# Tanh-GELU in one instruction, LayerNorm sums taken chunk by chunk, affine on ScalarE: a two-layer block on eight cores

**Profiler page.** How to read it: one execution, slowest core, us unless ns; L and a number is a source line. 1 busy time by engine, 2 the same in 40 slices (tenths; PEclk the granted TensorE clock), 3 DMA queues, 4 the chain that set the end, 5 groups by cost and what they waited for, 6 DMA issues and landing times.

```text
span 10812.6 us, 139957 instructions; the slowest of 8 cores (10778.6 to 10812.6 us)
## 1 busy us (share of the span) xinstructions
PE 8841.6 (82%) x47584; PEld 4296.2 (40%) x48288; DVE 3351.0 (31%) x5601; ACT 6031.9 (56%) x5720; POOL 0.2 (0%) x4
## 2 busy tenths in 40 slices
PE   6869788697886978879869697886978869788797
PEld 3424345243352433534334243352433524335343
DVE  3331343213423134221343213432134221342313
ACT  4555556455565555656545455564655645556565
POOL 0000000000000000000000000000000000000000
PEclk9989999898998989989989898998989989999899
DMA  7779775686746866358766686656867468673686
GB/s 220 224 223 295 235 237 188 222 295 228 241 141 225 296 235 238 129 199 293 246 227 226 222 295 233 240 189 224 293 223 252 142 222 295 231 243 112 217 293 229
DMA packets 405051, 2491.96 MB, mean 230 GB/s; under 512 B 46720, under 2 KB 63744, under 8 KB 116608
## 3 DMA queue, kind: packets, MB, share of 16 engines
q1 hardware_dynamic: 404352, 2482.95, 68.5%
HBM read 2449.22 MB, written 33.55 MB: 230 GB/s over the span
## 4 chain that ended last, share of the span: by engine, by line
PE 71%; DVE 12%; issue 7%; ACT 6%; DMA 2%; SPq 1%; DVEq 0%; ACTq 0%
PE mm L439 65%; ACT PT L794 2%; DVE tmp L498 2%; DMA stg<-wstream 2%; PE OS L769 2%; PE mm L446 2%; DVE tmp L497 1%; DVE R L499 1%; ACT wb L430 1%; PE S L783 1%; DVE tmp L461 1%; DVE tmp L458 1%; DVE tmp L664 1%; PE OS L771 1%; PE S L780 1%
## 5 line engine op out<-in xcount | busy, mean ns | idle before, releaser
L430 ACT ACTIVATE wb<-stg 128x2048 bf16<-128x2048 f32 x2248 | 4276.8, 1903 | 1886.8 <-PE mm L439 1183.7
L439 PE MATMUL mm<-XB,wb 128*128 128x512 bf16 x20016 | 4530.1, 381 | 495.9 <-ACT XB L503 341.0
L439 PEld LDWEIGHTS mm<-XB,wb 128*128 128x128 bf16 x20480 | 1971.8, 98 | 2974.8 <-issue 704.0
L439 PE MATMUL mm<-MIXF,wb 128*128 128x512 bf16 x10040 | 2220.6, 381 | 296.1 <-ACT wb L430 215.2
L439 PEld LDWEIGHTS mm<-MIXF,wb 128*128 128x128 bf16 x10240 | 1000.9, 98 | 1515.8 <-issue 326.6
L446 PE MATMUL mm<-wb,XB 128*128 128x128 bf16 x8192 | 505.7, 227 | 543.6 <-ACT wb L430 422.3
L836 DVE TENSOR_SCALAR tmp<-mm 128x512 f32<-128x512 f32 x512 | 354.0, 691 | 1514.7 <-PE mm L439 1514.7
L446 PEld LDWEIGHTS mm<-wb,XB 128*128 128x128 bf16 x8192 | 492.3, 102 | 556.1 <-issue 555.4
L794 ACT ACTIVATE PT<-S,cb_akey 128x256 bf16<-128x256 f32 x1152 | 520.0, 472 | 337.8 <-PE S L783 244.0
L439 PE MATMUL mm<-R,wb 128*128 128x512 bf16 x3040 | 692.7, 379 | 6.3 <-ACT wb L430 4.6
L837 ACT ACTIVATE MIXF<-tmp 128x512 bf16<-128x512 f32 x512 | 322.3, 629 | 656.6 <-DVE tmp L836 656.6
(11 more groups left out here) (102 smaller groups left out, 4195.4 us busy)
## 6 DMA issues: line engine op xcount, KB each, us to landing
stg<-wstream SPq DMA_DIRECT2D x2248, 1024.0 KB, 6.0
tmp<-xT SPq DMA_DIRECT2D x64, 256.0 KB, 6.0
R<-xT SPq DMA_DIRECT2D x64, 256.0 KB, 9.1
tmp<-wstream SPq DMA_DIRECT2D x128, 128.0 KB, 6.5
xscr<-R SPq DMA_DIRECT2D x64, 256.0 KB, 2.4
tmp<-xscr SPq DMA_DIRECT2D x64, 256.0 KB, 5.7
R<-xscr SPq DMA_DIRECT2D x64, 256.0 KB, 8.8
outT<-R SPq DMA_DIRECT2D x64, 256.0 KB, 3.1
```

The lines of the kernel that those rows point to most:

```text
L430: act(lambda e: e.activation(out=wb.t[:, 0:USZ], in_=sg.t[:, 0:USZ], func=AF.Identity), sg.a(), wb.a())
L439: pe(lambda e, kc=kc: e.matmul(psb.t[:], lhsT=wb.t[:, woff + kc * 128: woff + (kc + 1) * 128], rhs=act_fn(kc), start=(kc == 0), stop=(kc = ...
```

**Starting point.**

| what | value |
| --- | --- |
| time of the profiled execution | 10814.1 us |
| median of 2 runs (lowest, highest) | 11527.4 us (10814.1, 12240.7) |
| span of the profiled core | 10812.6 us |
| PE busy, share of the span | 8841.6 us, 82% |
| ACT busy, share | 6031.9 us, 56% |
| DVE busy, share | 3351.0 us, 31% |
| mean granted TensorE clock, core 2 | 0.937 |
| DMA rate over the span | 230 GB/s |
| chain that ended last: PE, DVE, issue, ACT, DMA | 71%, 12%, 7%, 6%, 2% |

**Computes.**

```python
def layer_norm(x, g, b):
    mu = jnp.mean(xf, axis=-1, keepdims=True)
    var = jnp.mean(jnp.square(xf - mu), axis=-1, keepdims=True)
    return ((xf - mu) * lax.rsqrt(var + LN_EPS)).astype(x.dtype) * g + b
...
for i in range(DEPTH):
    h = x @ w_in[i]
    z_a, z_b, z_q, z_k, z_v, z_g = jnp.split(h, splits, axis=-1)
    y_a = mixer_gmlp(z_a, ...)      # u, v = split(gelu(z_a)); v = layer_norm(v); u * (causal w_sp @ v + b_sp)
    y_b = mixer_pool(z_b, ...)
    y_c = mixer_moba(z_q, z_k, z_v) # block-sparse attention
    branch = jnp.einsum('bsnc,ncd->bsnd', ys, w_branch[i])
    gates = jax.nn.sigmoid(z_g).reshape(bsz, s, N_BRANCH, D_MODEL)
    mixed = jnp.sum(gates * branch, axis=2) @ w_out[i]
    x = layer_norm(ALPHA * x + mixed, ln1_g[i], ln1_b[i])
    ff = jnp.square(jax.nn.relu(x @ w_up[i])) @ w_down[i]
    ple = (p[i] @ w_ple[i]) * jax.nn.sigmoid(x @ w_ple_gate[i])
    x = layer_norm(ALPHA * x + ff + ple, ln2_g[i], ln2_b[i])
```

**Modification.** The GELU of gv and gu, before a copy, four VectorE operations and a sigmoid, becomes one activation that reads PSUM. The sums of each layer norm, before a loop of their own after the last chunk, are issued chunk by chunk: `ln_stats_chunk(dc)` stands right behind the update of R in the loops over `wo` and `pg`, and uses the two `S` PSUM banks. The last operation of the normalisation (times g, plus b) goes from VectorE to ScalarE; in layer norm 1 the bf16 copy is computed by ScalarE a second time from the same input.

```diff
--- before.py
+++ after.py
@@ -449,39 +449,31 @@
                                                     start=(kc == 0), stop=(kc == 15)),
                    wb.a() + xb.a(), psb.a(), inc=(tc == 3 and kc == 15))
 
-    GC = 1.5957691216057308
-
     def gelu_from_psum(psb, out_ap_fn, out_atoms, view3=False):
-        t1, _ = next_tmp()
-        t2, _ = next_tmp()
-        act(lambda e: e.activation(out=T(t1), in_=psb.t[:], func=AF.Identity), psb.a(), t1.a())
-        dve(lambda e: e.tensor_tensor(out=T(t2), in0=T(t1), in1=T(t1), op=ALU.mult), t1.a(), t2.a())
-        dve(lambda e: e.tensor_scalar(out=T(t2), in0=T(t2), scalar1=0.044715, scalar2=1.0, op0=ALU.mult, op1=ALU.add),
-            t2.a(), t2.a())
-        dve(lambda e: e.tensor_tensor(out=T(t2), in0=T(t2), in1=T(t1), op=ALU.mult), t1.a() + t2.a(), t2.a())
-        act(lambda e: e.activation(out=T(t2), in_=T(t2), func=AF.Sigmoid, scale=GC), t2.a(), t2.a())
         if view3:
-            dve(lambda e: e.tensor_tensor(out=out_ap_fn(), in0=T4(t2), in1=T4(t1), op=ALU.mult), t1.a() + t2.a(), out_atoms)
+            act(lambda e: e.activation(out=out_ap_fn(), in_=psb.t[:].rearrange("p (a b) -> p a b", a=4), func=AF.Gelu_apprx_tanh),
+                psb.a(), out_atoms)
         else:
-            dve(lambda e: e.tensor_tensor(out=out_ap_fn(), in0=T(t2), in1=T(t1), op=ALU.mult), t1.a() + t2.a(), out_atoms)
+            act(lambda e: e.activation(out=out_ap_fn(), in_=psb.t[:], func=AF.Gelu_apprx_tanh), psb.a(), out_atoms)
 
     ones_bf = cb["ones"]
 
     def mixf_f32(i):
         return MIXF.t[:, 2 * i:2 * i + 2, :].rearrange("p a b -> p (a b)").bitcast(F32)
 
+    def ln_stats_chunk(dc):
+        ps_sum, ps_sq = Sps[0], Sps[1]
+        t1, _ = next_tmp()
+        act(lambda e, t1=t1: e.activation(out=TB(t1), in_=R.t[:, dc, :], func=AF.Identity), R.a(dc), t1.a())
+        t2, _ = next_tmp()
+        act(lambda e, t2=t2: e.activation(out=TB(t2), in_=R.t[:, dc, :], func=AF.Square), R.a(dc), t2.a())
+        pe(lambda e, t1=t1: e.matmul(ps_sum.t[:], lhsT=ones_bf.t[:], rhs=TB(t1), start=(dc == 0), stop=(dc == 15)),
+           t1.a() + ones_bf.a(), ps_sum.a(), inc=True)
+        pe(lambda e, t2=t2: e.matmul(ps_sq.t[:], lhsT=ones_bf.t[:], rhs=TB(t2), start=(dc == 0), stop=(dc == 15)),
+           t2.a() + ones_bf.a(), ps_sq.a(), inc=True)
+
     def layer_norm_R(gk, bk, xb_out):
-        ps_sum = next_mm()
-        ps_sq = next_mm()
-        for dc in range(16):
-            t1, _ = next_tmp()
-            act(lambda e, dc=dc, t1=t1: e.activation(out=TB(t1), in_=R.t[:, dc, :], func=AF.Identity), R.a(dc), t1.a())
-            t2, _ = next_tmp()
-            act(lambda e, dc=dc, t2=t2: e.activation(out=TB(t2), in_=R.t[:, dc, :], func=AF.Square), R.a(dc), t2.a())
-            pe(lambda e, dc=dc, t1=t1: e.matmul(ps_sum.t[:], lhsT=ones_bf.t[:], rhs=TB(t1), start=(dc == 0), stop=(dc == 15)),
-               t1.a() + ones_bf.a(), ps_sum.a(), inc=True)
-            pe(lambda e, dc=dc, t2=t2: e.matmul(ps_sq.t[:], lhsT=ones_bf.t[:], rhs=TB(t2), start=(dc == 0), stop=(dc == 15)),
-               t2.a() + ones_bf.a(), ps_sq.a(), inc=True)
+        ps_sum, ps_sq = Sps[0], Sps[1]
         M, A, B = mixf_f32(0), mixf_f32(1), mixf_f32(2)
         Ma, Aa, Ba = MIXF.a(0, 2), MIXF.a(2, 4), MIXF.a(4, 6)
         dve(lambda e: e.tensor_scalar(out=M, in0=ps_sum.t[:], scalar1=1.0 / D, scalar2=None, op0=ALU.mult), ps_sum.a(), Ma)
@@ -496,11 +488,13 @@
             t1, _ = next_tmp()
             dve(lambda e, dc=dc, t1=t1: e.tensor_tensor(out=T(t1), in0=R.t[:, dc, :], in1=A, op=ALU.mult), R.a(dc) + Aa, t1.a())
             dve(lambda e, t1=t1: e.tensor_tensor(out=T(t1), in0=T(t1), in1=B, op=ALU.add), t1.a() + Ba, t1.a())
-            dve(lambda e, dc=dc, t1=t1: e.tensor_scalar(out=R.t[:, dc, :], in0=T(t1), scalar1=lcb[gk].t[:, dc:dc + 1],
-                                                        scalar2=lcb[bk].t[:, dc:dc + 1], op0=ALU.mult, op1=ALU.add),
+            act(lambda e, dc=dc, t1=t1: e.activation(out=R.t[:, dc, :], in_=T(t1), func=AF.Identity,
+                                                     scale=lcb[gk].t[:, dc:dc + 1], bias=lcb[bk].t[:, dc:dc + 1]),
                 t1.a() + lcb[gk].a() + lcb[bk].a(), R.a(dc))
             if xb_out is not None:
-                act(lambda e, dc=dc: e.activation(out=xb_out.t[:, dc, :], in_=R.t[:, dc, :], func=AF.Identity), R.a(dc), xb_out.a(dc))
+                act(lambda e, dc=dc, t1=t1: e.activation(out=xb_out.t[:, dc, :], in_=T(t1), func=AF.Identity,
+                                                         scale=lcb[gk].t[:, dc:dc + 1], bias=lcb[bk].t[:, dc:dc + 1]),
+                    t1.a() + lcb[gk].a() + lcb[bk].a(), xb_out.a(dc))
 
     def load_xbf(l, ti, xb):
         src = xT_d if l == 0 else scr_d
@@ -822,6 +816,7 @@
                 mm_f1(wb, 0, 16, mixact, MIXF.a(), psb)
                 dve(lambda e, dc=dc, psb=psb: e.scalar_tensor_tensor(out=R.t[:, dc, :], in0=R.t[:, dc, :], scalar=ALPHA, in1=psb.t[:],
                                                                      op0=ALU.mult, op1=ALU.add), R.a(dc) + psb.a(), R.a(dc))
+                ln_stats_chunk(dc)
             layer_norm_R("ln1g", "ln1b", xb1)
 
             if stop_stage == 8:
```

**Estimate beforehand.** TensorE was taken to set the pace in wo and pg. Interleave +58 us a tile, affine -18, GELU -19 and -3: +18, some +145 over eight tiles; with +40 for the clock, 10990 us, range 10840 to 11180.

**After the run.** The kernel now needs 3.3% more time.

The changed kernel is slower: the ratio to the kernel before is 1.033, 95% interval 1.030 to 1.037. It took 11179.7 to 11195.9 us in five executions (median 11188), the kernel before 10808.5 to 10814.1 us in three (median 10811), so about 375 us were lost; the ratio also counts a fourth execution of the kernel before, at 10880.0 us. The forecast was 10990 us, in a range that ended at 11180.

What follows compares the result with a forecast made beforehand.

Steps and rivals of the forecast that it cites:

- The length of TensorE's waits: In wo and pg, TensorE waits for its own unit's chain: 3.6 us a pg unit, 2.3 a wo unit.
- The tails saved: After wo and pg, the separate loop of sums, 16.8 us twice a tile, goes; some 4 us stay.
- The granted clock: In pg, part of the matmuls runs at 1.2 GHz: up to 15 us a tile, a third counted, +40 us.
- The affine on ScalarE: In both layer norms, VectorE's 2.05 us chain loses 0.55 us a chunk, 32 times: -18 us a tile.
- The GELU: In gv and gu, TensorE's wait for a cast goes: about -19 us a tile, -3 before the norm of v.
- The way to the other side: Stalls only 1.5 us in wo, 2.5 in pg: interleave costs 26 us a tile, rest returns 40; about 10700 us.

**Why the prediction was wrong.**

The forecast was 10990 us and the measured time 11180 to 11196, about 375 us above the kernel before where 180 had been forecast. The change was called most likely within 2%, and it came out 3.3% slower. In what follows, wo is the output product and pg the gate product; each has 16 units a tile, and a unit is one load of weights with its matmuls. Behind each unit one chunk is updated, whose two sums for the layer norm (over the chunk and over its square) are two more matmuls. The main cause of the slowdown is what was forecast: issuing the sums of each layer-norm chunk directly behind the update of that chunk. TensorE keeps program order, so the next unit's matmuls now wait for the whole path of the chunk through VectorE and ScalarE, which ran beside them before. With the sums put back into a loop of their own and nothing else altered, the kernel took 10447 to 10454 us instead of 11180 to 11196. So the interleave costs about 735 us, and the rest of the change gains 360. The mechanism was forecast; what failed was the size of its terms, above all what TensorE's waits would do to its clock.

- **The length of TensorE's waits (forecast 3.6 us a pg unit and 2.3 a wo unit): right in pg, a little short in wo.** At full clock a pg unit went from 3.88 to 7.62 us, +3.7, and a wo unit from 3.45 to 6.0, +2.55. From the update's start to the next unit it is 2.3 us in wo, as estimated, but before the change that unit had started a little ahead of the update.
- **The tails saved (the separate loops of sums, 16.8 us each, less what stays; the forecast's net of +58 us a tile takes off 28, where its own terms give 25.6 or 29.6): 26.8.** The path to the first operation on the mean shrank from 15.2 to 2.0 us in norm 1, counted from the last update, and from 16.6 to 2.9 in norm 2, counted from the last product. Waits and tails together came to about 68 us a tile with the clock at 1.00, where 58 had been forecast: 80 us too little over eight tiles.
- **The granted clock (forecast +40 us in all, a third of at most 15 us a tile, and only in pg): this is the step that failed.** It cost 175 to 190 us: 11.5 us a tile in pg, where 5 were counted, and 10.3 in wo, where nothing was. Nearly every second unit ran at 1.2 GHz for part of its matmuls, 5.30 us instead of 3.61 for the same sixteen (mean granted clock 0.68 against 1.00), in wo as well, where the wait before the sums is only 1.66 us. With dummy matmuls in the waits, which shorten no other path, the clock was 0.99 to 1.00 in both stages and these two 22 us a tile shorter, and the cores took about 190 us less. The evidence ahead was a clock of 0.52 over a stretch of 52 us with no matmul at all, which says nothing of short waits. The Trainium skill describes such a pattern in the page "TensorE: Matmul & The Clock Gate", section "HAM oscillation — how this bites in real kernels": bursts of matmuls with a wait in each round start again at half clock. This trace agrees in kind, with shorter waits (1.66 and 2.84 us before the sums) than that section's case, whose waits are put at 3 to 5 us, and with the fall in about every second round only.
- **The affine on ScalarE (forecast -18 us a tile): right, -20.** VectorE's chain per chunk fell from 2.05 to 1.40 us, and ScalarE kept up in both norms; the first feed-forward unit after norm 1 came 9.8 us earlier. One thing was not foreseen: ScalarE needs 0.80 us for the operation with a scale and a bias per partition, 0.63 without, so the two passes per chunk of norm 1 now fill ScalarE. The Trainium skill has this in the page "ScalarE: Activation LUTs", section "What ACT_TABLE_LOAD costs", at about 93 ns for each such operand; the trace agrees (612 against 801 ns, two operands).
- **The GELU (forecast -22 us a tile): right, about -23.5.** The gv and gu units (the first branch's two products) lost their wait for a cast that stood behind the sigmoid, and the norm of v starts sooner. A further ScalarE table load (1.28 us) now stands between gu and the first gate, in a stretch that became 2.6 us longer. That the affine has 20 and the GELU 23.5 is read from the stretches of the trace; neither was run without the other.
- **The way to the other side (stalls of 1.5 and 2.5 us because ScalarE's passes overlap): did not come.** The passes start 0.53 us apart, about as they did in the loop of sums before (0.52), and TensorE waits through VectorE's part in full.

Two rivals for the main cause were tried. That the ScalarE passes between the weight casts slow the stages was tested by moving only the sums on TensorE one unit later: wo fell to 3.9 and pg to 5.2 us a unit, the time to 10465 us. So the place in TensorE's order is the cause; ScalarE's order has about 1 us a pg unit. That the loss was spread over the other parts of the change is ruled out by the 10447 us without the interleave. Not tried was the interleave alone on the kernel before, so that the costs add up is an inference from the stages of the trace.

**What to carry to other kernels.**

Before an instruction is put behind its producer, look at which engine runs it and what stands behind it in that engine's order: two sums that take 0.43 us of TensorE cost 3.7 us a unit because the chunk still had to pass two other engines. Issue it one unit later and the wait is gone, though then the next engine's order (here the weight casts on ScalarE) has to be looked at as well. When a change puts a regular gap into a stage that ran without one, price the granted clock too: here it was about a quarter of the whole cost of the interleave, and it showed as two lengths of the same group of matmuls in turn.

**What the runs showed of the hardware.**

- Waits of 1.66 us (wo) and 2.84 us (pg) before the sums, once per unit of 6 to 7.6 us, brought the granted clock of a stage to 0.87 to 0.90, with units wholly at 2.4 GHz and partly at 1.2 GHz nearly in turn; 5 to 8 useless matmuls in each wait brought it back to 0.99 to 1.00 and took about 190 us off the cores' time.
- A ScalarE activation of 128x512 took 0.60 to 0.63 us, and 0.80 us with scale and bias per partition. Its tanh-GELU took 0.60 us from PSUM, no longer than a copy or a sigmoid.
